# New planned places for the side work of a fused decoder layer, and the last FFN1 down projection as two halves side by side

**Profiler page.** How to read it: one execution, slowest core, us unless ns; L and a number is a source line. 1 busy time by engine, 2 the same in 40 slices (tenths; PEclk the granted TensorE clock), 3 DMA queues, 4 the chain that set the end, 5 groups by cost and what they waited for, 6 DMA issues and landing times.

```text
span 2368.3 us, 39933 instructions; the slowest of 8 cores (2350.2 to 2368.3 us)
## 1 busy us (share of the span) xinstructions
PE 2235.9 (94%) x13408; PEld 1243.4 (53%) x13408; DVE 1409.0 (59%) x2935; ACT 750.9 (32%) x1554; POOL 363.8 (15%) x312
## 2 busy tenths in 40 slices
PE   1898989899999999998899999999999999999998
PEld 1564545455555556644455555555555555555555
DVE  5555544745545542376667576757585857575645
ACT  2421211312212222344233334333333333433221
POOL 0001220201210110012103030303030303020210
PEclk9999999999999999999999999999999999999999
DMA  9975899888557322242837474647464646464657
GB/s 312 299 214 154 188 160 196 218 153 190 148 137 224 129 68 81 86 133 63 269 127 229 159 223 162 227 148 238 145 238 136 241 135 242 139 240 141 242 187 232
DMA packets 179080, 429.28 MB, mean 181 GB/s; under 512 B 83264, under 2 KB 105536, under 8 KB 157376
## 3 DMA queue, kind: packets, MB, share of 16 engines
q1 hardware_dynamic: 143888, 410.82, 55.3%
q0 software_dynamic: 33696, 14.62, 5.1%
q10 hardware_dynamic: 1296, 1.29, 0.2%
HBM read 385.33 MB, written 56.10 MB: 186 GB/s over the span
## 4 chain that ended last, share of the span: by engine, by line
PE 76%; DVE 6%; DMA 6%; issue 5%; SPq 2%; POOL 2%; ACT 2%; DVEq 0%; POOLq 0%; ACTq 0%
PE ps L504 23%; PE ps L695 21%; PE ps L711 9%; PE ps L548 8%; PE ps L624 3%; PE ps L607 2%; PE ps L679 2%; PE ps L681 2%; POOL t_arena L1273 2%; PE ps L530 1%; DMA t_arena<-scr_x 1%; DVE t_arena L979 1%; DVE t_stt L954 1%; PE ps L642 1%; DMA t_arena<-w_out_l 1%
## 5 line engine op out<-in xcount | busy, mean ns | idle before, releaser
L504 PE MATMUL ps<-t_arena 128*128 128x384 bf16 x3872 | 644.8, 330 | 26.4 <-ACT t_arena L783 19.2
L695 PE MATMUL ps<-t_arena 128*128 128x384 bf16 (+1 forms) x3872 | 630.5, 322 | 20.6 <-DVE t_arena L1191 9.4
L504 PEld LDWEIGHTS ps<-t_arena 128*128 128x128 bf16 x3872 | 381.8, 99 | 284.7 <-issue 39.5
L695 PEld LDWEIGHTS ps<-t_arena 128*128 128x128 bf16 x3872 | 375.7, 98 | 261.4 <-issue 36.5
L1266 POOL TENSOR_TENSOR t_stt<-t_stt,t_mhalf 128x1 f32<-128x1 f32 x195 | 117.7, 604 | 1641.9 <-DVE t_stt L962 1584.5
L711 PE MATMUL ps<-t_arena 128*128 128x512 bf16 x1408 | 321.6, 379 | 1.0 <-DMA t_arena<-scr_d 1.0
L548 PE MATMUL ps<-t_arena 128*128 128x512 bf16 x1320 | 291.9, 381 | 3.3 <-DVE t_arena L1071 3.3
L1071 DVE TENSOR_TENSOR t_arena<-ps,t_sg 128x384 bf16<-128x384 f32 x242 | 133.5, 556 | 251.7 <-PE ps L504 218.9
L954 DVE BATCH_NORM_STATS2 t_stt<-t_arena 128x6 f32<-128x512 f32 x386 | 251.5, 683 | 30.3 <-DMA t_arena<-x_c 27.0
L1273 POOL TENSOR_TENSOR t_arena<-t_arena 128x1024 f32<-128x1024 f32 x95 | 228.4, 2404 | 265.7 <-DVE t_arena L979 265.7
L772 ACT ACTIVATE t_arena<-t_arena,t_stt 128x1024 f32<-128x1024 f32 x95 | 118.1, 1244 | 372.1 <-DVE t_stt L966 372.1
(11 more groups left out here) (93 smaller groups left out, 1527.6 us busy)
## 6 DMA issues: line engine op xcount, KB each, us to landing
t_arena<-scr_gu SPq DMA_DIRECT2D x121, 1024.0 KB, 8.2
t_arena<-scr_d SPq DMA_DIRECT2D x44, 1024.0 KB, 6.1
t_arena<-w_ada_t SPq DMA_DIRECT2D x72, 512.0 KB, 10.0
t_arena<-x_c SPq DMA_DIRECT2D x66, 512.0 KB, 6.7
t_arena<-scr_x SPq DMA_DIRECT2D x65, 512.0 KB, 7.0
t_arena<-ffn_w_gu SPq DMA_DIRECT2D x44, 512.0 KB, 11.7
t_arena<-ffn_w_down SPq DMA_DIRECT2D x44, 512.0 KB, 7.0
scr_x<-t_arena SPq DMA_DIRECT2D x33, 512.0 KB, 3.2
```

The source lines that it names most:

```text
L504: ins = e.matmul(ps[bank][:, 0:384], lhsT=wgu[j][:, kc, g, fc % 2 * 128:(fc % 2 + 1) * 128], rhs=hT[:, kc, :], start=(kc == 0), stop=(kc = ...
L695: ins = e.matmul(ps[bank][:, 0:T], lhsT=wv[:, kc, g, fc % 2 * 128:(fc % 2 + 1) * 128], rhs=hTc[:, kc, 0:T], start=(kc == 0), stop=(kc == 7))
```

**Starting point.**

- time, median of 3 executions: 2368.0 us (2366.81 to 2493.16)
- profiled execution, own time: 2369.84 us
- its span (slowest core; the others from 2350.2): 2368.3 us
- granted TensorE clock, mean by core: 0.987 to 0.991 of full speed
- PE (TensorE matmul) busy: 2235.9 us, 94%
- DVE (VectorE) busy: 1409.0 us, 59%
- ACT (ScalarE) busy: 750.9 us, 32%
- POOL (GpSimd) busy: 363.8 us, 15%
- moved by DMA: 429.28 MB, mean 181 GB/s

**Reference program.**

```python
D_MODEL, D_FF, WINDOW, BLOCK = 1024, 2816, 128, 128     # 8 query heads, 2 KV heads of 64; 4 pooling groups of 128

def modulate(x, shift, scale):
    return _ln_stats(x) * (1.0 + scale[:, None, :]) + shift[:, None, :]

def swiglu(h, w_gate, w_up, w_down):
    return (jax.nn.silu(h @ w_gate) * (h @ w_up)) @ w_down

def token_mix(h, w_in, sinks, pool_w_mix, pool_scale, w_out):
    proj = h @ w_in                                     # 1280 columns: q, k, v, pooling input
    ...
    a = sliding_window_sink_attention(q, k, v, sinks)   # (B,S,512)
    m = multiscale_pool(pin, pool_w_mix, pool_scale)    # (B,S,512)
    return jnp.concatenate([a, m], axis=-1) @ w_out

def reference(x, c, w_ada, b_ada, ...):
    mod = (jax.nn.silu(c) @ w_ada[l] + b_ada[l]).reshape(b, N_MOD, D_MODEL)   # N_MOD = 9
    ...
    x = layer_norm(ALPHA * x + 0.5 * g1 * swiglu(modulate(x, sh1, sc1), FFN1), ln1_g, ln1_b)
    x = layer_norm(ALPHA * x + g2 * token_mix(modulate(x, sh2, sc2), ...), ln2_g, ln2_b)
    x = layer_norm(ALPHA * x + 0.5 * g3 * swiglu(modulate(x, sh3, sc3), FFN2), ln3_g, ln3_b)
    return x
```

**Change tried.** All planned times behind the first pair of tiles move to an earlier clock (`base`, `p0`, and constants that follow from them), and the dots on `w_ada`, the folds, the gate rows on PE, the projections' pieces and the norms and transposes ahead of FFN2's first tile get other distances. In the last down projection of FFN1 the last block's two halves of 512 columns run side by side, row block by row block, so that four groups of `wd1` rows are free before its end; the loads of FFN2's weights 1 to 4 wait for these. The sums are the same. The diff, cut:

```diff
         def p0(k, q):
-            return 50 + 5.75 * k + 2.87 * q
+            return 57 + 5.1 * k + 2.55 * q
         def base(t):
-            return 262 + 87 * (t - 2)
+            return 250 + 86 * (t - 2)
...
-            return DN9 + 7.3 * (6 * (t - 9) + 2 * b + h)
+            return DN9 + 8 * (6 * (t - 9) + 2 * b + h)
...
         def att_at(gb):
-            return DN9 - 6 + 16 * b if m == 0 else cbase(m) - (145 if m == 1 else 168) + 14.3 * b
+            return DN9 + (-6, 10, 33)[b] if m == 0 else cbase(m) - (145 if m == 1 else 168) + 14.3 * b
...
         def n3_at(gb):
-            return cbase(m) - 39.2 + 6 * b
+            return DN9 + (53, 59, 78)[b] if m == 0 else cbase(m) - 39.2 + 6 * b
...
         def tr_at(tag, r):
-            return cbase(t) - 20 + 3.3 * r
+            return cbase(t) - (13 if t == 0 else 20) + (2.2 if t == 0 else 3.3) * r
...
         def ada_at(i, j):
-            return 286 + 60 * i + 7.2 * j
+            return 268 + 67.2 * i + 8.4 * j
         def fwo_at(c):
-            return ada_at(1, 0) + 6 + 15 * c
+            return ada_at(1, 0) + 10 + 22 * c
         def fw2_at(k):
-            return gate_row_at(8) + 14 + 5.2 * k
+            return gate_row_at(8) + 18 + 5 * k
...
             def down1(t):
-                for b in range(3):
+                for b in range(2 if t == 10 else 3):
...
+            def last_down1():
+                banks = []
+                for fc in range(NFC):
+                    yield dn_at(10, 2, 0) + 0.45 * fc
+                    for h in range(2):
+                        if fc == 0:
+                            bank, before = bank_for(("dn", 10, 2, h), "f", ((EV, ("x1", 32, h)),), add_at(32, h) + 0.7)
+                            banks.append(bank)
+                            for s, v in due(*before):
+                                e.wait_ge(s, v)
+                        ins = e.matmul(ps[banks[h]][:], lhsT=aTs[1][:, fc, 256:384], rhs=wd1[fc][:, h * 512:(h + 1) * 512],
+                                       start=(fc == 0), stop=(fc == NFC - 1))
+                        if fc == NFC - 1:
+                            ins.then_inc(*DN.tick((10, 2, h)))
+                        elif h == 1 and fc % 4 == 3 and fc < 16:
+                            ins.then_inc(*WDR.tick(fc))
...
             def gate_row(sec):
-                    yield gate_row_at(sec) + 2.5 + 1.5 * h
+                    yield gate_row_at(sec) + (2.5 if sec == 2 else 9) + 1.5 * h
...
             def wmix():
-                        yield fwo_at(4 + g) + 12.5 + 0.5 * h
+                        yield fwo_at(4 + g) + 16.5 + 0.5 * h
...
             def proj(m):
-                        yield at + 3.3 * c
+                        yield at + 1.3 * c
-                yield at + 13.2
+                yield at + 5.2
-                    yield at + (13.3 if m < 0 else 16.5 + 3.5 * b)
+                    yield at + (5.3 if m < 0 else 6.5 + 2.2 * b)
...
             def fold1():
-                    yield 145.7 + 2.3 * k
+                    yield 145.7 + 2.5 * k
...
             def ada_load(i, sec):
-                    yield ada_at(i, j) - 13
+                    yield ada_at(i, j) - 15.5
...
             def weights():
                     elif n < 6:
-                        yield cbase(0) - 2 + 0.1 * n
-                        free = [(DN, (10, 2, 1))]
+                        yield dn_at(10, 2, 0) + (1.8 * n if n < 5 else 10.5)
+                        free = [(WDR, 4 * n - 1) if n < 5 else (DN, (10, 2, 1))]
```

More of the change, by code:

```diff
@@ L211, in build_once @@
         PT, PV, PL, MO = event("probs_transposed"), event("pv_done"), event("pool_done"), event("mixout_done")
-        GR, WM = event("gate_row_done"), event("wmix_done")
+        GR, WM, WDR = event("gate_row_done"), event("wmix_done"), event("wd1_read")
         AFF, HTA, SIL, GCA, GRA = event("normed"), event("ht_act"), event("silu_done"), event("gucast_act"), event("gate_row_copied")
@@ L266, in dn_at @@
             if t == 0:
-                return 232.0
+                return 220.0
             if t == 1:
-                return 232 + 4.9 * (2 * b + h)
+                return 220 + 4.9 * (2 * b + h)
             if t < 9:
                 return base(t) + 58 + 4.8 * (2 * b + h)
-            return DN9 + 7.3 * (6 * (t - 9) + 2 * b + h)
+            return DN9 + 8 * (6 * (t - 9) + 2 * b + h)
         def gu2_at(m, fc):
@@ L304, in proj_at @@
         def proj_at(m):
-            return {-1: at9(27) - 16.15, 0: at9(33) - 13.05, 1: DN9 + 43}.get(m, cbase(m) - 181.2)
+            return {-1: at9(27) - 8.15, 0: at9(33) - 13.05, 1: DN9 + 43}.get(m, cbase(m) - 181.2)
         def n1_at(t, b):
@@ L310, in n1_at @@
             if t == 2:
-                return 205 + 8 * b
+                return 200 + 5 * b
             if t < 10:
-                return base(t - 1) + 14 + 5 * b
+                return base(t - 1) + 16 + 6 * b
             return base(8) + 36 + 5 * b
@@ L328, in tail_at @@
                 if t < 2:
-                    return (235.7, 238.9, 241.5, 243.6, 256.5, 260.0)[gb]
+                    return (223.7, 226.9, 229.5, 231.6, 244.5, 248.0)[gb]
                 return dn_at(t, b, 1) + 6.5
@@ L335, in add_at @@
             if gb < 3:
-                return 231.5 + 0.7 * (2 * gb + h)
+                return 219.5 + 0.7 * (2 * gb + h)
             if gb < 6:
-                return (238.2, 243.0, 254.8, 255.6, 258.2, 259.0)[2 * (gb - 3) + h]
+                return (226.2, 231.0, 242.8, 243.6, 246.2, 247.0)[2 * (gb - 3) + h]
             return dn_at(gb // 3, gb % 3, h) + 5.0
@@ L402, in tr_at @@
             if kind == "t1":
-                return 30 + 0.6 * r if t == 0 else 66 + 0.6 * r if t == 1 else base(8) + 60 + 4.8 * r
+                return 30 + 0.6 * r if t == 0 else 69 + 0.6 * r if t == 1 else base(8) + 60 + 4.8 * r
             if kind == "t2":
                 return at9(19) - 0.52 + 0.1 * r if t == -1 else at9(31) - 1.52 + 0.3 * r
-            return cbase(t) - 20 + 3.3 * r
+            return cbase(t) - (13 if t == 0 else 20) + (2.2 if t == 0 else 3.3) * r
         def evac_at(tag, r):
@@ L413, in mod_at @@
             if kind == "t1":
-                return (240 if t == 2 else base(t - 1) + 69) + 0.5 * kc
+                return (228 if t == 2 else base(t - 1) + 69) + 0.5 * kc
             return (DN9 + 15 if t == 1 else cbase(t) - 186) + 0.5 * kc
@@ L419, in trans_dma_at @@
             if kind == "t1":
-                return 228.0 if t == 2 else base(t - 1) + 57
+                return 216.0 if t == 2 else base(t - 1) + 57
             return DN9 + 2 if t == 1 else cbase(t) - 200
@@ L517, in first_down @@
                 for fc in range(NFC):
-                    yield 197 + 1.6 * fc
+                    yield 185 + 1.6 * fc
                     if fc == 0:
@@ L521, in first_down @@
                             for h in range(2):
-                                bank, before = bank_for(("dn", 0, b, h), "f" if 2 * b + h < 4 else "x", ((EV, ("x1", b, h)),), 232.2 + 0.7 * (2 * b + h))
+                                bank, before = bank_for(("dn", 0, b, h), "f" if 2 * b + h < 4 else "x", ((EV, ("x1", b, h)),), 220.2 + 0.7 * (2 * b + h))
                                 banks.append(bank)
@@ L565, in gate_row @@
                 for h in range(2):
-                    yield gate_row_at(sec) + 2.5 + 1.5 * h
-                    bank, before = bank_for(("gr", sec, h), "x", ((GRA, (sec, h)),), gate_row_at(sec) + 4.1 + 1.5 * h)
+                    yield gate_row_at(sec) + (2.5 if sec == 2 else 9) + 1.5 * h
+                    bank, before = bank_for(("gr", sec, h), "x", ((GRA, (sec, h)),), gate_row_at(sec) + (4.1 if sec == 2 else 10.6) + 1.5 * h)
                     for s, v in due((GCO, sec), *before):
@@ L576, in wmix @@
             def wmix():
-                yield 285
-                bank, before = bank_for(("wmixT",), "x", ((WMA, "T"),), 286.6)
+                yield 273
+                bank, before = bank_for(("wmixT",), "x", ((WMA, "T"),), 274.6)
                 for s, v in due((D_WMIX, "in"), *before):
@@ L585, in wmix @@
                     for h in range(2):
-                        yield fwo_at(4 + g) + 12.5 + 0.5 * h
-                        bank, before = bank_for(("wmo", g, h), "x", ((WMA, (g, h)),), fwo_at(4 + g) + 14.1 + 0.7 * h)
+                        yield fwo_at(4 + g) + 16.5 + 0.5 * h
+                        bank, before = bank_for(("wmo", g, h), "x", ((WMA, (g, h)),), fwo_at(4 + g) + 18.1 + 0.7 * h)
                         for s, v in due((WMA, "T"), (FWO, 4 + g), *before):
@@ L601, in proj @@
                     for c in range(4):
-                        yield at + 3.3 * c
-                        bank, before = bank_for(("q", m, c), "x", ((QKA, ("q", m, c)),), at + 3.3 * c + 2.0)
+                        yield at + 1.3 * c
+                        bank, before = bank_for(("q", m, c), "x", ((QKA, ("q", m, c)),), at + 1.3 * c + 1.9)
```

(54 more changed lines are left out.)

**After the run.** The edit saved 1.6% of the run time.

The three executions compared took 2328.34, 2329.16 and 2330.26 us, against 2368.33 us before: a ratio of 0.9837, with an interval of 0.9815 to 0.9859, or 1.6% less time (2368.33 - 2329.16 = 39.2 us).

What follows compares the result with a forecast made beforehand. TensorE was taken to bound the kernel, busy for 94% of the span. Tiles 14 us, clock 4 us and seam 6.3 and 2 us give 26 us, less 4 us for new waits: 2368 - 22 = 2346 us, range 2322 to 2370.

Steps and rivals of the forecast that it cites:

- The waits of TensorE in the early FFN1 tiles: FFN1 tiles, 300 to 600 us: two thirds of 20.8 us idle time gone (14 us), plus 4 us from the clock.
- the distances between producers and TensorE: FFN1 tiles: gate row and W_out products placed further behind their producers, against waits of 6.8 and 7.2 us; no separate gain.
- the wider spacing on VectorE: FFN1 tiles: dots and folds spaced wider, against 6.8 us of waits for products VectorE delivers late; no separate gain.
- The seam to FFN2: Between FFN1 and FFN2: the 6.3 us wait for the first scr_gu transfers goes, and 2 of 4.1 us for VectorE's transposed tile.
- The projections in a burst: Regrouped projections running in a burst: 4 us taken back for new waits of TensorE.
- its way to a slower end: Ten later mixer tiles: TensorE waits on projection drains, 41 us in all, ending at 2387 us; slower by over 2% 0.03.
- The start: Start of the kernel: only reordered, its waits being for transfers and casts; nothing counted.

**Why the prediction was right or wrong.**

The main cause of the measured 39 us is the order of side work on the in-order engines, in three stages, and the last down projection's new halves have no measurable part in it. With the spread of dots, gate rows and folds under the FFN1 tiles taken back alone, the changed kernel's span rose from 2319.9 to 2339.5 us (19.6 us; 18.3 us over all executions). With the old spacing of the mixer's projections alone it rose to 2329.9 us (10.0 us; 8.6 us over all executions). The start, up to the end of the first down projection, gained 10.1 us by the traces (216.0 to 205.9 us). Together that is 37 to 40 us; the median spans of the two kernels differ by 40.4 us in the profiled executions (2360.3 and 2319.9 us) and by 35.2 us over all of them.

- **Direction and size class: right, in part by luck.** Forecast were 22 us less (2346 us, 2322 to 2370) and 0.87 for a change within 2%; it was 1.6% less, 2329 us. The range held, near its lower end. The sum was too small by 17 us, and that is what is left of larger errors that partly cancelled: about 10 us at the start that it did not count and about 15 us at the projections (11 us gained where it charged 4 us) on one side, and about 10 us at the seam (8.3 us counted, 1.3 us lost) on the other.
- **The waits of TensorE in the early FFN1 tiles: right in place and size.** The prediction took 14 us of idle time and 4 us of clock from them. The stage from the first down projection's end to the last gate/up matmul of FFN1 lost 18.2 us on the core read (21.0 us between the medians). In it TensorE's idle time fell from 19.6 to 5.8 us, and its time at the lower of the two granted clocks (1.2 GHz) from 17.1 to 3.4 us: 13.8 us of idle time and 4.4 us besides. About a third to a half of it comes from the distances between producers and TensorE that the prediction named: with these alone taken back the span rose by 9.7 us (5.3 us over all executions), and TensorE waited 6.2 us for the gate column again. The rest falls to the wider spacing on VectorE, which the prediction named too but did not split off; this share is known only as the difference of two runs.
- **The seam to FFN2: wrong.** The prediction took 6.3 us of waiting for the first FFN2 weights and 2 us of the wait for VectorE's transposed tile as gone. The first did go, but the stage from FFN1's last gate/up matmul to FFN2's first tile's end became 1.3 us longer (198.1 to 199.4 us). The wait for the transfers (4.0 us on the core read) had stood beside waits for VectorE and ScalarE, and with the transfers early TensorE waits for those: its waits at the seam add up to 17.8 us before and 18.1 us after. With the last block's halves one after the other again and the weights loaded late, the span was 2321.2 us (2321.8 against 2322.0 us over all executions), and no wait for these weights came back. So the part of the change that was built for this seam is worth about nothing. The prediction also had the cause of the late transfers wrong: it took them to be held by the last down projection, but before the change they were issued 13 us after its end, behind a store that stood ahead of them in SyncE's order; with the old halves in the new order they were issued 0.1 us after its end, ahead of that store. This is read from the two traces; no run changed this order alone.
- **The projections in a burst: wrong in sign.** The prediction charged 4 us for new waits, and made a wait in each of ten later tiles its way to a slower end. The trace of before had the answer: in each later tile the first scores stood directly behind the k projection and waited 0.9 us for ScalarE's copy of k, 7.4 us in eight waits. The burst puts k ahead and the v projection's 6.7 us of matmuls between, which hide the copy. The stage of the later tiles fell by 11.3 us; with the old spacing back it took 995.0 us again, in place of 984.4, and the same eight waits of 7.4 us returned. About 3 us of that stage were not attributed. No new waits came with the burst: VectorE held the start of the projections for 2.7 us before and 2.6 us after, over eight tiles. The prediction priced this step from one wait at the seam and left out the waits of the later tiles, where the sum over many tiles makes a wait of under 1 us count.
- **The start: wrong.** The prediction counted nothing, since the waits there were for transfers and casts. But VectorE's folds of the down weights, which wait for their transfers, stood between the products, and TensorE waited 4.9 us for the last product before the first down projection; its granted clock was 0.57 from 184 to 192 us. With the new pace of the first tiles and of that fold alone, the wait was 2.4 us, the clock 1.00, and the first down projection ended 5.5 us earlier; the span fell by 6.3 us over all executions. Planning the second tile's transposes 3 us later brought 2.9 us more there; the last 1.7 us were not taken apart.
- **Open: whether those 2.9 us reached the end.** With the later transposes added, the span was 2349.3 against 2348.8 us in the profiled executions, and 2350.0 against 2350.9 us over four executions each, which differ by 5 to 6 us among themselves. The gain may have been lost in the tiles behind, or may be hidden by this spread.

**What to carry to other kernels.**

In a program with in-order engines and a static order, look for waits that recur in each tile, however short, and put independent work of the same engine between a producer and its consumer across engines: a wait of 0.9 us in each of eight tiles made up 7.4 of the about 10 us that this stage gained, as much as the whole start. Before building something that starts a transfer earlier, find what holds its issue (here a store ahead of it in the same queue) and add up the waits beside it: if other engines' work ends within a few us of the transfer, the wait only changes its name. And before a few us are shared out between parts of a change, compare several executions: a single one gave the distances 9.7 us, four gave them 5.3 us.

**What the runs showed of the hardware.**

One wait of TensorE cost more than its length because the clock fell with it: at the start of the kernel before, TensorE stood idle for 4.9 us from 182.0 us on, its granted clock was 0.50 from 185 to 191 us, and the first down projection took 30.83 us, against 28.65 us in a run in which the wait was 2.4 us and the clock stayed at 1.00; so 2.2 us came on top of the wait. In the later tiles the waits of at most 1.5 us left the clock at 1.00; a window of the kernel before:

```profile
1260.00:2200.00 940.00, 922.70 (x5719) 508.70 (x5718) 641.87 (x1422) 355.73 (x834) 165.74 (x139) 1.00 0.56 190
```

The Trainium skill, page "TensorE: Matmul & The Clock Gate", section "Part 1: The HAM clock gate", describes two levels for a busy and an idle array, 2.4 and 1.2 GHz. The traces agree for the undisturbed cores: the clock of 0.57 over 8 us is a stretch at 0.50, the lower level, and a rest at 1.00, the higher one.
